# Unread fp32 products of constants between the blocks of a two-layer model on one core

## What was changed

A new part, `keep_busy(at, n, bank, waits)`, issues `n` matmuls on TensorE: the identity against 512 columns of the constants, plain fp32, into a PSUM bank that nobody reads. It is added to eight blocks, to seven at the end (1000.0) and to one at the beginning (-30.0). Where it waits, it waits for the last reader of bank 0. The count is 68 in all.

```diff
+        def keep_busy(at, n, bank, waits=()):
+
+            def on_pe(pe):
+                yield at
+                for wait in waits:
+                    pe.wait_ge(*wait)
+                for _ in range(n):
+                    nc.tensor.matmul(ps[:, bank], ident, cst[:, 0:HALF], start=True, stop=True)
+            return Part(None, on_pe)
...
-            side_by_side(heads_in, gate_to_memory(heads_in.end, 0, outbox, PAIRS, 1.4, 1), scores(), Part(rows))
+            side_by_side(heads_in, gate_to_memory(heads_in.end, 0, outbox, PAIRS, 1.4, 1), scores(), Part(rows),
+                         keep_busy(1000.0, 6, 0, [(level_s.sem, 28)]))
...
-            side_by_side(values, gate_to_memory(values.end, 1, outbox, PAIRS, 1.3, 1), outputs())
+            side_by_side(values, gate_to_memory(values.end, 1, outbox, PAIRS, 1.3, 1), outputs(),
+                         keep_busy(1000.0, 5, 0, [(normed_s.sem, 4)]))
...
-            side_by_side(gate, gating(), queries, convolution(), inputs, Part(None, ready), merging)
+            side_by_side(gate, gating(), queries, convolution(), inputs, Part(None, ready), merging,
+                         keep_busy(1000.0, 8, 0))
...
-            side_by_side(values, gating_, og, states())
+            side_by_side(values, gating_, og, states(), keep_busy(1000.0, 5, 0, [(v_taken.sem, 4)]))
...
-            side_by_side(activation(), glu, gated(), memory(), merging)
+            side_by_side(keep_busy(-30.0, 7, 0), activation(), glu, gated(), memory(), merging)
...
-            side_by_side(parts_of_y(), merge_part(0.0, 2, 1, YP, scope, None, PAIRS, 1.0, MP, None, parts_there))
+            side_by_side(parts_of_y(), merge_part(0.0, 2, 1, YP, scope, None, PAIRS, 1.0, MP, None, parts_there),
+                         keep_busy(1000.0, 10, 0))
...
-                side_by_side(first, closing, Part(None, None, rope_sines, rope), *parts)
+                side_by_side(first, closing, Part(None, None, rope_sines, rope), *parts,
+                             keep_busy(1000.0, 13, 0, [lo_s.at(5)]))
...
-            side_by_side(inputs, recurrence(), closing, gating())
+            side_by_side(inputs, recurrence(), closing, gating(), keep_busy(1000.0, 14, 0, [i_s.at(6)]))
```

## The computation

```python
z = h @ w_in
o_gla = gla_attention(heads(gq), heads(gk), heads(gv), heads(g_log))
y_gla = rms_norm(o_gla, gla_norm_w) * silu(gr)
y_ml = sigmoid(mo) * mlstm_memory(q, k, v, i_pre, f_pre)
y_s5 = gelu(s5_ssm(su, ...)); y_s5 = y_s5 * sigmoid(y_s5 @ s5_glu_w + s5_glu_b)
merged = g0 * (y_gla @ proj_gla) + g1 * (y_ml @ proj_ml) + g2 * (y_s5 @ proj_s5)
x = x + (1 + gt1) * rms_norm(merged @ w_out, post1_w)
x = x + (1 + gt2) * rms_norm((silu(gate) * up) @ ffn_w_out, post2_w)
# second model: layer 0 latent attention, layer 1 recurrence, both with a memory branch
x = layer_norm(ALPHA * x + mix_0(x, memory) @ w_out_2[0], ...)
x = layer_norm(ALPHA * x + mix_1(x, memory) @ w_out_2[1], ...)
```

## The kernel as it stood

| what | us or share |
|---|---|
| median of 3 runs | 3321.97 |
| profiled execution, span | 3327.0 |
| PE busy | 3077.8 (93%) |
| DVE, ACT, POOL busy | 39%, 29%, 24% |

### Its profile

How to read it: one execution, slowest core, us unless ns; L and a number is a source line. 1 busy time by engine, 2 the same in 40 slices (tenths; PEclk the granted TensorE clock), 3 DMA queues, 4 the chain that set the end, 5 groups by cost and what they waited for, 6 DMA issues and landing times. The chain is left out here.

```text
span 3327.0 us, 33614 instructions
## 1 busy us (share of the span) xinstructions
PE 3077.8 (93%) x14024; PEld 2305.5 (69%) x14024; DVE 1302.5 (39%) x1342; ACT 977.6 (29%) x1264; POOL 809.4 (24%) x380
## 2 busy tenths in 40 slices
PE   8899999999989898999999999998789998899886
PEld 3677777877766576688888787776466666667565
DVE  5153111333425443300000245331656663528555
ACT  3232222212134123311111354332233441247312
POOL 1223112215332122322222345322021211223100
PEclk9999999999989899899999999998789999999897
DMA  9411111252132342111111233312100001111201
GB/s 355 140 52 58 57 51 57 108 177 77 64 131 92 107 172 72 55 44 50 44 44 50 75 112 123 112 51 86 57 19 15 20 14 70 64 70 38 92 13 51
DMA packets 76485, 261.01 MB, mean 78 GB/s; under 512 B 8048, under 2 KB 12384, under 8 KB 75328
## 3 DMA queue, kind: packets, MB, share of 16 engines
q1 hardware_dynamic: 76352, 259.13, 22.1%
HBM read 207.10 MB, written 51.99 MB: 78 GB/s over the span
## 5 line engine op out<-in xcount | busy, mean ns | idle before, releaser
L278 POOL TENSOR_TENSOR w_lo_sb<-raw_w_sb,w_hi_sb 128x1024 fp32r<-128x1024 f32 x231 | 579.5, 2509 | 2003.1 <-ACT w_hi_sb L269 2002.9
L269 ACT ACTIVATE w_hi_sb<-raw_w_sb 128x1024 fp32r<-128x1024 f32 x231 | 243.1, 1052 | 418.1 <-PE ps L286 369.0
L286 PE MATMUL ps<-merged_parts_hi_sb,w_hi_sb 128*128 128x512 f32 x832 | 336.0, 404 | 16.4 <-PEq L533 7.7
L286 PE MATMUL ps<-merged_parts_lo_sb,w_hi_sb 128*128 128x512 f32 x832 | 332.3, 399 | 0.0
L286 PE MATMUL ps<-h_hi_sb,w_hi_sb 128*128 128x512 f32 x720 | 296.4, 412 | 14.7 <-PEq L907 11.1
L286 PE MATMUL ps<-h_lo_sb,w_hi_sb 128*128 128x512 f32 x720 | 288.4, 401 | 0.0
L286 PE MATMUL ps<-merged_parts_hi_sb,w_lo_sb 128*128 128x512 f32 x832 | 274.1, 398 | 0.0
L286 PE MATMUL ps<-h_hi_sb,w_lo_sb 128*128 128x512 f32 x720 | 245.1, 400 | 0.0
L286 PE MATMUL ps<-z_lo,w_hi_sb 128*128 128x512 f32 x512 | 205.8, 402 | 0.0
L286 PEld LDWEIGHTS ps<-merged_parts_hi_sb,w_hi_sb 128*128 128x128 f32 x832 | 158.4, 190 | 61.9 <-issue 13.8
L2768 DVE TENSOR_TENSOR ffn_hidden_sb<-ffn_hidden_sb,ps 128x1024 f32 x20 | 24.4, 1221 | 426.0 <-PE ps L286 426.0
(11 more groups left out here) (571 smaller groups left out, 5571.9 us busy)
## 6 DMA issues: line engine op xcount, KB each, us to landing
raw_w_sb<-in_w SPq DMA_DIRECT2D x231, 512.0 KB, 3.2
ada_w_sb<-in_ada SPq DMA_DIRECT2D x48, 512.0 KB, 7.2
inbox_sb<-gates_out SPq DMA_DIRECT2D x24, 512.0 KB, 4.1
gates_out<-outbox_sb SPq DMA_DIRECT2D x16, 512.0 KB, 2.6
inbox_sb<-sums_out SPq DMA_DIRECT2D x16, 512.0 KB, 4.7
spilled_sum<-x_sb SPq DMA_DIRECT2D x32, 256.0 KB, 2.0
x_sb<-spilled_sum SPq DMA_DIRECT2D x2, 4096.0 KB, 13.5
x_sb<-in_x SPq DMA_DIRECT2D x4, 1024.0 KB, 10.9
```

Of the source, the lines that this page charges most:

```text
L269: nc.scalar.activation(w_hi[:, n % RING].rearrange("p t m -> p (t m)"), raw_w[:, n % RAW], ACT.Copy).then_inc(w_rounded.sem, 1)
L278: nc.gpsimd.tensor_tensor(w_lo[:, n % RING].rearrange("p t m -> p (t m)"), raw_w[:, n % RAW], flat_hi, ALU.subtract).then_inc(w_split.sem, 1)
L286: mm = nc.tensor.matmul(o, wt, xs, start=start and part == 0 and xs is x_hi, stop=stop and part == 1)
```

## Timing with the edit

Slower: a run takes 0.88% more time than it did.

The kernel after takes 3351.29 us (median of 4 runs, 3348.05 to 3353.85) against 3324.77 us before: ratio 1.0088, interval 1.0063 to 1.0114. It is slower, by about 29 us of the ratio and 26.5 us of the medians. The profiled executions differ by 24.7 us.

A forecast was written before the change was run, and what follows sets the result against it. The prediction took the kernel to be bound by TensorE, busy in 93% of the span. It set 29 us of cost against 13 us of clock gain, about 15 us slower, and forecast 3335 us, range 3312 to 3352.

The forecast's parts named there:

- That a filler costs 0.86 us: Each of the 68 unread products was priced like an existing product of the same form, 0.86 us at full clock.
- That TensorE holds the block's end until its queue is empty: At block ends, TensorE was expected to arrive only with its queue empty, so fillers cost what outlasts the other engines.
- the way to the other side: At block ends, TensorE's sequencer passes while the array works; overshoot 2 us or less per gap, covered by clock gain: 3313 us.
- The sum of the delays: Over the gaps at block ends, fillers outlasting the other engines were to cost 29 us together.
- the five short places: Short gaps where other engines need 1 to 2 us (5.8 at 1215), fillers 4.3 to 8.6: about 15 us together.
- the two others: Block ends ahead of the memory branches, at 2301 and 3123: thirteen and fourteen fillers delay the load about 7 us each.
- The clock's gain: Behind the seven gaps, fillers were to avoid slow-clock losses, about 13 us in all.
- two gaps, where 2.9 and 2.7 us were lost: Stretches behind the gaps before 341.73 and 1215.48, whose slow-clock losses were read as 2.9 and 2.7 us.

## Review

### Why the prediction was half right

**The main cause.** The fillers stand in front of the block's end, and no engine passes that end before TensorE has run the last of them. This holds up the kernel by 30.5 us in all. The clock gives back about 8 of them in four places and costs 3 in the memory branches, so that 26.5 us are lost by the medians. Most of the loss is at the two memory branches, where 13 and 14 products take 11.2 and 12.0 us and the other engines need 4 to 5. The loads of keys and values, which belong to the next block, are issued 7.70 and 7.33 us later. With these 27 products alone the kernel took 3342.67 us against 3323.77 us before. Without them, with the other 41, it took 3330.76 us. With twice as many (26 and 28, 3358.69 us) the same loads came 18.9 and 19.3 us later, with five and five 0.8 and 0.0 us.

**That a filler costs 0.86 us: right.** Records start 0.43 us apart and there are two for a product; thirteen last 11.2 us.

**That TensorE holds the block's end until its queue is empty: right.** The prediction named this as what it expected, and the opposite as the way to the other side: the sequencer passing on while the array works, 3313 us. The trace shows TensorE's sequencer in the `DRAIN` that stands at the block's end from 2311.0 to 2318.9 us, with the last filler's end at 2318.87. The step from 13 to 26 products moved the load by 11.16 us, or 0.86 us a product, which is the whole price of each. The seven products at the beginning of a block, whose end they do not hold, moved nothing: 7.35 us from the block's first load to its first real product, against 7.34.

**The sum of the delays, forecast at 29 us: right.** Measured between the same two events in both traces, in us:

```
fillers   between which events                             before   after   held up
6         last store's issue to next block's first product   1.73    5.20     3.47
5         the same                                           1.32    3.97     2.65
8         the same                                           3.69    6.92     3.23
5         store's issue to next block's first load           0.73    3.89     3.16
10        last subtraction's start to the first product      1.69    4.61     2.92
13        store's issue to the key load                      3.01   10.71     7.70
14        last eviction's start to the key load              4.90   12.23     7.33
```

Together 30.5 us: 15.4 at the five short places (15 forecast) and 15.0 at the two others (14 forecast).

**The clock's gain, forecast at 13 us over seven gaps: wrong, and this is the step that failed. It was about 5 us net.** It was read from two gaps, where 2.9 and 2.7 us were lost, and carried over to all seven. At four of the five short places the gain came: the granted clock stayed at 1.00 behind the fillers, where it had fallen to 0.50 (1.2 GHz) in the kernel before. By the matched instructions of VectorE, 2.77 us were regained behind the first gap, 1.6 behind the 5 fillers (2.65 held up, 1.09 left), 0.97 behind the 8 and about 3 behind the 10. That is 8 us against this one execution of the kernel before. In the profiled executions that have no filler there, the same stretches differ by up to 1.6 us from before, either way; against the mean of the six such executions, that of before among them, it is about 7. At the fifth short place, with 5 and 7 fillers around 980 us, nothing came back: behind the seven only three real products ran before TensorE waited again, and the clock was 0.50 from 989.4 to 1003.0, where before it was 0.50 from 983.5 to 996.3.

In the two memory branches, which the prediction counted as gaps like the others, it was a loss of 2.5 and 0.5 us. (Of the 2.5, 0.4 had come before the first product, 5.06 us behind the key load instead of 4.68; the 0.5 is smaller than the stretch varies by itself.) There the delayed load leaves TensorE idle behind the fillers once more, 5.71 us ahead of 2324.57, and the clock falls at 2324.0. The products of the branch in the kernel before:

```profile
2318.99 2.18 PE L3225 MATMUL ps<-mla_qm_sb,mem_k_sb 65*128 65x512 f32 x4
```

and after:

```profile
2334.24 3.78 PE L3239 MATMUL ps<-mla_qm_sb,mem_k_sb 65*128 65x512 f32 x4
```

The same four records take 3.78 us instead of 2.18. The first 17 us of the branch had a granted clock of 0.67 before, and after:

```profile
2324.30:2341.30 17.00, 14.96 (x41) 8.45 (x42) 6.03 (x5) 3.53 (x4) 2.34 (x1) 0.51 0.10 31
```

The clock itself, first in the kernel before, where the stretch of 0.50 began while TensorE waited, then after, where it fell together with the first product:

```profile
2303.60:2309.80 6.20, 0.00 (x1) 0.03 (x1) 1.29 (x2) 3.08 (x4) 0.00 (x0) 0.50 0.47 166
2309.80:2317.20 7.40, 5.80 (x25) 3.88 (x26) 2.51 (x3) 2.32 (x2) 2.35 (x1) 0.50 0.22 71
2318.90:2324.00 5.10, 0.00 (x0) 0.00 (x0) 1.29 (x2) 2.96 (x3) 0.00 (x0) 1.00 0.53 155
```

Before, 6.2 us of half rate passed without a product; now all of it lies on real products. The Trainium skill, "TensorE: Matmul & The Clock Gate", Part 1, says that the throttled state is the default and that activity releases it; this trace agrees (0.51 behind 5.71 us of idleness, 1.00 behind the fillers at 343).

So it is 30.5 us held up, 8 given back at four short places and 3 lost in the branches, which makes 25 to 26 us. The profiled executions differ by 24.7. The medians agree, though their intervals are some 8 us wide either way: with the fillers of the short places alone the kernel took 7.0 us more than before where 15.4 were held up, so 8.4 came back; with those ahead of the memory branches alone it took 18.9 more where 15.0 were held up, so 3.9 were lost. In a few stretches that the fillers do not explain, the shift also moved by 1 to 2 us either way (302 to 346, 400 to 476, 1018 to 1152).

**The time.** 3335 us was forecast, 3351.29 measured, at the very edge of the range that ended at 3352. The cost of the fillers and what they hold up were right; the loss of 26.5 us by the medians is twice the 13 that were forecast, because the clock's gain was put at 13 instead of 5. A smaller part is the sum itself: 29 less 13 is 16, which gives 3338 and not 3335. The right sum would have set the clock's gain only for gaps behind which real products follow without a further wait: 30 held up less 8, and nothing for the branches.

### What to carry to other kernels

An instruction that nobody reads is free only as long as its engine still arrives at the next meeting point before the others. Count the slack to that point, at the rate at which the filler will run, and not the length of the idle stretch: an idle time that spans a block's end, a store's wait and a load cannot be filled from in front of the end, because the part behind starts only when the filler is done. And a clock kept up through a gap pays only when real products follow at once; if the engine goes idle once more behind the filler, the slow time is merely moved, and it may land on work where it used to land on waiting. Behind the block's end the same count applies to the next one: five products there held nothing up at the first end, and then outlasted the wait for the keys by 2.7 us, since they ran at half rate.

### What the runs showed of the hardware beyond that

Executions of one and the same kernel differ more than the effects asked for: the kernel before ranged from 3302.59 to 3334.17 us over 30 runs. The matched traces show where: in stretches where nothing was changed, such as 302 to 346 us, the kernel with five products behind the block's end was 5.47 us shorter than that of before. Stretches at a steady full clock repeat to some hundredths of a us (545 to 700: 0.01 or less in every trace). The time between two neighbouring events, or the shift of a matched instruction, is therefore worth far more here than a difference of two profiled spans.

In the kernel with five products behind the block's end these took 7.04 us instead of 4.45, because the 4.14 us of idleness ahead of them had already brought the clock down. Those ahead of the second branch took 6.95 us behind 4.99 us of idleness. Fillers that come behind an idle time of that length pay the slow rate themselves before the products behind them gain: the next eight took 1.19 us instead of 2.04, but began 2.7 us later.
